# Mask products, first output tile and first key of a two-layer attention trunk put in another order

**Profiler page.** How to read it: one execution, slowest core, us unless ns; L and a number is a source line. 1 busy time by engine, 2 the same in 40 slices (tenths; PEclk the granted TensorE clock), 3 DMA queues, 4 the chain that set the end, 5 groups by cost and what they waited for, 6 DMA issues and landing times.

```text
span 1740.5 us, 21889 instructions
## 1 busy us (share of the span) xinstructions
PE 1714.0 (98%) x8633; PEld 1445.9 (83%) x8633; DVE 1089.4 (63%) x1498; ACT 852.8 (49%) x1203; POOL 141.9 (8%) x140
## 2 busy tenths in 40 slices
PE   8999999999999999999999999999999999999997
PEld 6888888888898888888888888888888988888886
DVE  8887877665557534364597777867655665343545
ACT  7576666665445414131466755766544453232223
POOL 0111211111200000000001111111111000000000
PEclk9999999999999999999999999999999999999999
DMA  4121112122332222222321211122224222222222
GB/s 149 67 77 61 60 68 69 67 72 85 124 131 73 97 97 97 97 98 97 116 85 64 76 61 61 61 73 73 73 85 156 75 98 97 97 97 97 97 97 73
DMA packets 47496, 152.10 MB, mean 87 GB/s; under 512 B 5153, under 2 KB 9633, under 8 KB 47394
## 3 DMA queue, kind: packets, MB, share of 16 engines
q1 hardware_dynamic: 45664, 147.42, 24.5%
q10 hardware_dynamic: 1730, 3.28, 0.5%
HBM read 146.49 MB, written 4.19 MB: 87 GB/s over the span
## 4 chain that ended last, share of the span: by engine, by line
PE 83%; issue 7%; DVE 6%; ACT 3%; POOL 1%; DMA 0%; DVEq 0%; ACTq 0%; SPq 0%; POOLq 0%
PE bank L564 77%; PE bank L569 3%; PE bank L822 1%; PE bank L873 1%; POOL mix L2290 1%; ACT w_hi L1027 1%; DVE w_lo L1570 0%; DMA x<-in_x 0%; DVE h_lo L1605 0%; DVE hf L1617 0%; PE bank L573 0%; PE bank L672 0%; DVE x L1626 0%; DVE fb L1816 0%; ACT dn L1084 0%
## 5 line engine op out<-in xcount | busy, mean ns | idle before, releaser
L564 PE MATMUL bank<-h_hi,w_hi 128*128 128x512 f32 (+1 forms) x1224 | 477.7, 390 | 5.0 <-DVE h_lo L1605 2.8
L564 PE MATMUL bank<-h_hi,w_lo 128*128 128x512 f32 (+1 forms) x1224 | 472.3, 386 | 0.0
L564 PE MATMUL bank<-h_lo,w_hi 128*128 128x512 f32 (+1 forms) x1224 | 472.2, 386 | 0.0
L1027 ACT ACTIVATE w_hi<-raw 128x1024 fp32r<-128x1024 f32 (+2 forms) x269 | 271.1, 1013 | 219.7 <-DMA raw<-in_w 219.2
L1570 DVE TENSOR_TENSOR w_lo<-raw,w_hi 128x1024 fp32r<-128x1024 f32 (+2 forms) x269 | 317.0, 1182 | 63.9 <-ACT w_hi L1027 57.2
L564 PEld LDWEIGHTS bank<-h_hi,w_hi 128*128 128x128 f32 x1224 | 230.5, 188 | 55.0 <-issue 5.5
L564 PEld LDWEIGHTS bank<-h_hi,w_lo 128*128 128x128 f32 x1224 | 230.2, 188 | 47.0
L564 PEld LDWEIGHTS bank<-h_lo,w_hi 128*128 128x128 f32 x1224 | 230.6, 188 | 45.1 <-issue 1.7
L564 PE MATMUL bank<-u_hi,w_hi 128*128 128x512 f32 (+1 forms) x560 | 208.0, 371 | 0.0
L564 PE MATMUL bank<-u_hi,w_lo 128*128 128x512 f32 (+1 forms) x560 | 207.7, 371 | 0.0
L564 PE MATMUL bank<-u_lo,w_hi 128*128 128x512 f32 (+1 forms) x560 | 207.7, 371 | 0.0
(11 more groups left out here) (266 smaller groups left out, 2745.9 us busy)
## 6 DMA issues: line engine op xcount, KB each, us to landing
raw<-in_w SPq DMA_DIRECT2D x251, 512.0 KB, 3.2
x<-in_x SPq DMA_DIRECT2D x16, 256.0 KB, 3.3
side_raw<-in_w SPq DMA_DIRECT2D x6, 512.0 KB, 5.0
x_spill<-x ACTq DMA_DIRECT2D x8, 256.0 KB, 2.2
x<-x_spill SPq DMA_DIRECT2D x8, 256.0 KB, 3.2
out_y<-x SPq DMA_DIRECT2D x8, 256.0 KB, 2.1
raw<-in_w SPq DMA_DIRECT2D x8, 192.0 KB, 2.4
raw<-in_w SPq DMA_DIRECT2D x8, 128.0 KB, 2.3
```

The lines of the kernel that those rows point to most:

```text
L564: mm = pe.matmul(o, s, m, start=start and i == 0 and j == 0, stop=last and i == n - 1 and j == 2, skip_group_check=True)
L1027: act.activation(chunk_in(gc, w_hi, side_hi)[:, 0:w], chunk_in(gc, raw, side_raw)[:, 0:w], ACT.Copy)\
```

**Timings so far.**

| | before |
|---|---|
| median of 3 runs | 1742.46 us (1742.21 to 1742.78) |
| profiled execution, own time | 1742.36 us |
| its span in the trace | 1740.5 us |
| TensorE matmul busy | 1714.0 us, 98% of the span |
| VectorE / ScalarE / GpSimd busy | 1089.4 / 852.8 / 141.9 us |
| granted TensorE clock, mean | 0.997 of full speed |
| idle TensorE, first causal head of layer 1 (46 to 62 us) | 1.5 us in two waits |
| idle TensorE, banded stage of layer 1 (155 to 260 us) | 2.2 us in six waits |

**Task.**

```python
# branch A: causal attention from latents, 8 heads (64 dims + 32 rotary dims shared by all keys)
s = (q_nope @ k_nope.T + q_pe @ k_pe.T) * scale;  s = where(key <= query, s, -inf)
o_a = (softmax(s) @ v) @ w_o_mla
# branch B: banded attention, 8 query heads on 2 key heads, window 128, blocks of 128, a sink per head
s = rope(q) @ rope(k).T * 64**-0.5;  s = where(in window, s, -inf)
m = maximum(max(s), sink);  p = exp(s - m)
o_b = ((p / (sum(p) + exp(sink - m))) @ v) @ w_o_swa
# branch C: stick-breaking attention, then o_c; gates; x += norm((g0*o_a + g1*o_b + g2*o_c) @ w_out); MLP
```

**Patch.** In the banded scores the mask products come first and open the accumulation in the banks (`start=True`), and wait only for the banks; the scores follow and wait for the rotated queries. The second rotation moves into the middle of the projection tile behind it. For each pair, the first output tile of branch A precedes the values of the previous head; ScalarE and VectorE take their steps for the pair in a matching order. The first causal head waits for the low part of its own key, and for the second key of the bank only ahead of the last piece of scores, which writes the bank that the keys were in; VectorE forms the shared rotary key before it splits weight chunk 7 and before it scales the first query.

```diff
-                def add(o, stationary, moving):
-                    return pe.matmul(o, stationary, moving, start=False, stop=True, skip_group_check=True)
+                def add(o, stationary, moving, start=False):
+                    return pe.matmul(o, stationary, moving, start=start, stop=True, skip_group_check=True)
...
-                def scores(pieces, banks, keys, queries):
+                def scores(pieces, banks, keys, queries, last_bank_free=None):
                     for n, (j, q0, w, b, col) in enumerate(pieces):
+                        if last_bank_free and n + 1 == len(pieces):
+                            pe.wait_ge(*last_bank_free)
...
                 def mla_scores(h):
                     s = h % 2
                     pe.wait_ge(*mq_l(h + 1))
-                    pe.wait_ge(*k_freed(h - s))
+                    if s:
+                        pe.wait_ge(*k_freed(h - s))
+                    else:
+                        pe.wait_ge(*mk_l(h // 2 + 1))
...
-                           lambda q0, w: (mq_hi[:, s, q0:q0 + w], mq_lo[:, s, q0:q0 + w]))
+                           lambda q0, w: (mq_hi[:, s, q0:q0 + w], mq_lo[:, s, q0:q0 + w]),
+                           None if h else k_freed(0))
...
                 def band_scores(t):
+                    both = cst[:, MASK_CAUSAL:MASK_PREV + 1, :].rearrange("p a c -> p (a c)")
+                    pe.wait_ge(*p_exp(banks_of(HEADS + 2 * t)))
+                    for r in range(2):
+                        add(band[r][0][:, :].rearrange("p (a c) -> p a c", a=2), cst[:, IDENT, :],
+                            both.unsqueeze(1).broadcast_to([P, 2, 2 * P]), start=True)
+                        add(band[r][1][:, 0:2 * P], cst[:, IDENT, :], both, start=True)
+                        add(band[r][1][:, 2 * P:3 * P], cst[:, IDENT, :], cst[:, MASK_CAUSAL, :])
                     pe.wait_ge(*rpo_l(t + 2))
-                    pe.wait_ge(*p_exp(banks_of(HEADS + 2 * t)))
...
-                                pe.matmul(band[r][b][:, col:col + w], (wk_lo if i == 2 else wk_hi)[rows, j * P:(j + 1) * P],
-                                          (wq_lo if i == 1 else wq_hi)[rows, t, q0:q0 + w], start=col == 0 and i == 0,
-                                          stop=i == 2, skip_group_check=True)
+                                mm = pe.matmul(band[r][b][:, col:col + w], (wk_lo if i == 2 else wk_hi)[rows, j * P:(j + 1) * P],
+                                               (wq_lo if i == 1 else wq_hi)[rows, t, q0:q0 + w], start=False,
+                                               stop=i == 2, skip_group_check=True)
                         if n % 2:
-                            both = cst[:, MASK_CAUSAL:MASK_PREV + 1, :].rearrange("p a c -> p (a c)")
-                            for r in range(2):
-                                if b == 0:
-                                    mm = add(band[r][0][:, :].rearrange("p (a c) -> p a c", a=2), cst[:, IDENT, :],
-                                             both.unsqueeze(1).broadcast_to([P, 2, 2 * P]))
-                                else:
-                                    add(band[r][1][:, 0:2 * P], cst[:, IDENT, :], both)
-                                    mm = add(band[r][1][:, 2 * P:3 * P], cst[:, IDENT, :], cst[:, MASK_CAUSAL, :])
                             mm.then_inc(score_full.sem, 2)
...
# TensorE
-                    rotate(2)
-                    tile(("swa_q", 2), h_hi, h_lo)
+                    tile(("swa_q", 2), h_hi, h_lo, None, lambda: rotate(2))
...
                     for t in range(PAIRS):
                         n = 2 * t
+                        out_tile(0, n)
                         if t:
                             band_values(n - 1)
-                        out_tile(0, n)
                         band_shift(n)
...
# ScalarE
-                        else:
+                        soft_exp(HEADS + n)
+                        if t:
                             soft_out(HEADS + n - 1)
-                        soft_exp(HEADS + n)
                         band_hi(n)
...
# VectorE, first causal head
-                    split(7)
                     dve.wait_ge(*freed(("latent", 3)))
                     dve.tensor_tensor(ra[HEAD:P, :], rb[0:HEAD, :], rb[HEAD:P, :], ALU.add).then_inc(kr_sum.sem, 1)
-
-                    mla_q(0)
+                    split(7)
+
                     dve.wait_ge(*kr_hi(1))
                     dve.tensor_tensor(mk_lo[HEAD:P, 0, :], ra[HEAD:P, :], mk_hi[HEAD:P, 0, :].bitcast(F32),
                                       ALU.subtract).then_inc(kr_lo.sem, 1)
+                    mla_q(0)
...
# VectorE, banded pairs
                         band_biggest(n)
-                        if t:
-                            band_den(n - 1)
-                        else:
+                        band_biggest(n + 1)
+                        if t == 0:
                             rope_turn(2, ("swa_q", 1), wq_lo[:, 1, :], wq_hi[:, 1, :])
                             split(C["swa_q", 2] + 2)
                             rope_in(3, ("swa_q", 2), 0.125)
-                        band_biggest(n + 1)
                         mixed(n)
                         if t:
+                            band_den(n - 1)
                             soft_out(HEADS + n - 1)
```

**Forecast.** TensorE, busy 98% of the span, was taken as the bound. Per layer 0.9 + 0.5 + 0.2 - 1.3 = 0.3 us saved, 0.6 us in all, gave 1741.8 us, range 1738.0 to 1744.0.

**After the run.** New time over old: 1.0042, so close to no change.

| | before | changed |
|---|---|---|
| median of 5 runs | 1742.21 us (1741.51 to 1742.78) | 1749.93 us (1747.21 to 1751.15) |
| ratio to before, 95% interval | | 1.0042 (1.0027 to 1.0056) |
| profiled execution, own time | 1742.36 us | 1748.68 us |
| its span | 1740.5 us | 1746.9 us |

The kernel became 7.7 us slower. The page of the changed kernel: span, then busy time and share by engine.

What follows compares the result with a forecast made beforehand.

Steps and rivals of the forecast that it cites:

- the first pair's term: First banded pair, per layer: masks ahead of scores and two vanished waits (rotated queries, rotation) save about 0.9 us.
- Second pair, about 0.5 us: Second banded pair, per layer: the only later pair with room to gain from earlier masks, about 0.5 us.
- Third pair and last pair: Third: no gain. Last: ScalarE's exponentials before inversion, unhidden by a projection tile, start next scores about 1.3 us later.
- the rival forecast: Later pairs: inverted order costs each 1.3 us, not just the last; about 1746.5 us; slower by over 0.2% given 0.11.
- First head, about 0.2 us gained: First causal head: scores could start 0.7 us sooner, but the next tile waits for VectorE; about 0.2 us left.

**Why the prediction was wrong.**

The prediction was 1741.8 us, no difference, with 0.11 for slower by over 0.2%; measured were 1749.93 us against 1742.21.

**The main cause was not in the sum at all.** In the first banded pair the change has VectorE form the second head's maximum (two groups of operations, 1.9 us) before it takes in the third query tile. That intake frees the PSUM bank in which the second output tile is then accumulated. Before, the bank came free at 173.9 us and TensorE wanted it at 174.9: about 1 us of slack. The change moves the intake 1.9 us back and TensorE, with its masks first and two waits gone, 1.3 us forward, so TensorE waits 2.2 us in layer 1 and 2.6 in layer 2, where the slack was 0.6. Timeline of the kernel before, all engines, layer 1 (L1748 is the intake, L1676 begins the second head's maximum, the last line is the second output tile):

```profile
173.24 0.68 DVE L1748 SCALAR_TENSOR_TENSOR ra<-bank,cf 128x512 f32<-128x512 f32 x1
...
173.84 1.07 DVE L1676 TENSOR_SCALAR bmx<-bank,vec_all 128x256 fp32r<-128x256 f32 x2
...
174.87 0.46 PE L564 MATMUL bank<-o_hi,w_hi 128*128 128x512 f32 x1
```

The idle stretch is followed in the profiled execution by 3.4 us at half clock, 1.7 us more in each layer. With VectorE's order in the first pair put back alone the kernel took 1744.27 us, 2.5 over before in place of 7.7, so this order is 5.2 of the 7.7; with TensorE kept busy in the wait by unused products it took 1746.91 and the clock stayed at full speed, so about 2.5 of the 7.7 are the clock. With VectorE's move alone in the old kernel the wait was 0.9 to 1.3 us, the clock did not fall, and the loss was 1.9 us.

**The step that failed** is the first pair's term, "about 0.9 us" won by the masks and two waits that go. It ended the first pair at its scores and put VectorE's new order there, and the bank that it holds, at nothing without a reason. The saving up to the first output tile was real, 1.27 us, more than forecast (a block of scores with its masks took about 2.6 us in place of 3.1, so the masks saved 0.5 and not 0.35); but the tiles behind it hang on VectorE too, and the next stretch gave back 3.79. Even with VectorE's order put back nearly all of the 1.27 us is lost again: the wait for the bank and a wait for GpSimd's maximum take 0.32 and 0.70 us in layer 1, 0.67 and 0.73 in layer 2.

**Second pair, about 0.5 us:** right. It took 0.54 us less from the previous values to the shift.

**Third pair and last pair.** The prediction had zero and a loss of 1.3 us. Measured were 0.68 and 1.04 us lost. The mechanism named for the last pair, ScalarE inverting the denominator behind the exponentials with no tile to hide it, is what the trace shows: VectorE waits 1.48 us for the inversion, the values behind it 0.88 us for VectorE, and the second head's exponentials, which release the next branch's scores, start 1.03 us later after the shift. That the order also reaches the third pair stood only in the rival forecast, while the main one took the VectorE chain behind the shift as left where it was. It was not: VectorE runs late through the second pair, and the third pair's first maximum starts 0.7 us later after the previous values. With the later pairs alone put back on all engines the kernel took 1745.93 us, and both stretches were those of before.

**First head, about 0.2 us gained:** wrong in sign, 0.2 us lost. That the tile's wait on VectorE takes the saving back was right (0.50 to 1.38 us). But VectorE now forms the rotary key's low part ahead of the first query's scaling, which starts 1.76 us after TensorE's first query product in place of 1.56, and from there to the second query's scaling it takes 8.8 us in both kernels.

**The rival forecast of 1746.5 us** was that the later pairs' order costs each later pair 1.3 us. That order is the smaller part of the loss: in layer 1 it cost 0.68 and 1.04 us against 0.47 won in the second pair, and 2.5 us stayed when the first pair's order alone was put back. The range of 1738.0 to 1744.0 and the 0.11 rested on TensorE's waits for probabilities and maxima; a bank coming free was in no term. With both orders put back, and masks, second rotation and first head as changed, the kernel took 1742.27 us beside 1741.73, no difference. So the forecast's 0.9 us a layer does not reach the time even without the two orders: TensorE's waits for the previous head's output grew from 1.9 to 5.1 us, and 1.0 for the bank and 1.4 for GpSimd's maximum are there. That the time of that kernel is close to the forecast is no support for the sum.

**What to carry to other kernels.**

When an in-order engine's steps are swapped, list everything that the delayed step releases, buffers included, and compare the slack of each release with the sum of both shifts: the step later, its consumer sooner. Here 1.9 and 1.3 us met 1 us of slack. Time saved ahead of a stretch that another engine paces is only a longer wait, and here TensorE's waits of 2.2 and 2.6 us cost a second time through its clock; a few unused products in the wait tell the two costs apart.

**What was not expected of the hardware.**

An idle stretch of 2.2 to 2.6 us inside a stream in which TensorE had been busy without a gap for the 5 us before was followed by a granted clock of 0.66 over the next 5 us, 3.4 us at the lower of its two levels. Waits of 0.9 to 1.4 us elsewhere in the same stage left it at 1.00. The start of the program, which the change does not touch, shows the same. TensorE waits there for VectorE's low part of the normalised input, for a time that differs between the kept traces. The kernel before, with the granted clock behind the wait:

```profile
11.61 0.50 PE L564 MATMUL bank<-h_hi,w_hi 128*128 128x512 f32 x1 [2.60 <-DVE h_lo L1605]
```

```profile
10.00:20.00 10.00, 8.39 (x30) 6.76 (x31) 9.36 (x15) 10.00 (x18) 0.00 (x0) 0.83 0.61 244
```

In four of the seven kept traces this wait is 2.1 to 2.6 us, and 3.4 us at the lower level follow each time (the kernel before, the later pairs put back, both orders put back, the wait filled); in the other three it is 0.8 to 1.4 us, and the clock stays at 1.00. With the long wait of the first pair, which two of the traces have in both layers, that makes eight waits of 2.1 to 2.6 us, all followed by a slow stretch.

How many slow stretches an execution has seems to differ: the five runs of the changed kernel spread from 1747.21 us at a mean clock of 0.997 to 1751.15 at 0.994. Only one of the five has a kept trace, with two, so what decides between executions in the first pair stays open.
